# Moving strip loads to GpSimd's queue, reordering the first x and weight loads, and merging the softmax reciprocals in a hybrid decoder layer

**Profile.** How to read it: one execution, slowest core, us unless ns; L and a number is a source line. 1 busy time by engine, 2 the same in 40 slices (tenths; PEclk the granted TensorE clock), 3 DMA queues, 4 the chain that set the end, 5 groups by cost and what they waited for, 6 DMA issues and landing times.

```text
span 3294.7 us, 55308 instructions; the slowest of 8 cores (3271.7 to 3294.7 us)
## 1 busy us (share of the span) xinstructions
PE 3139.7 (95%) x20347; PEld 1806.2 (55%) x20347; DVE 1390.0 (42%) x2201; ACT 1308.0 (40%) x2150; POOL 268.2 (8%) x427
## 2 busy tenths in 40 slices
PE   5899998999788899999999999999999999999999
PEld 2344443444555566666666665444566666665444
DVE  4354542443899944444444444000144444442000
ACT  4335442345889842234444444000144444441000
POOL 1123220000000013310000000000000000000000
PEclk8999999999999999999999999999999999999999
DMA  8443438021877455544444444667344444464654
GB/s 190 129 153 126 131 101 154 27 72 37 239 203 210 165 134 162 176 108 78 77 73 73 74 87 84 166 138 148 82 74 74 74 76 77 78 109 92 139 129 94
DMA packets 124085, 380.01 MB, mean 115 GB/s; under 512 B 15408, under 2 KB 65968, under 8 KB 105392
## 3 DMA queue, kind: packets, MB, share of 16 engines
q0 software_dynamic: 29792, 185.22, 30.6%
q1 hardware_dynamic: 94032, 191.26, 19.2%
HBM read 473.06 MB, written 67.51 MB: 164 GB/s over the span
## 4 chain that ended last, share of the span: by engine, by line
PE 83%; DMA 6%; DVE 4%; issue 3%; ACT 3%; SPq 1%; DVEq 0%; ACTq 0%; POOL 0%; POOLq 0%
PE pp L1422 36%; PE pp L1435 18%; PE pp L1399 6%; PE pp L531 5%; PE pp L523 5%; PE pp L555 3%; PE pp L545 3%; DMA raw<-strip 3%; PE pp L1058 2%; ACT PT L1102 2%; PE pp L1040 2%; DMA xr<-xT 1%; DMA wub<-w_up 1%; DVE PT L1136 1%; DVE PT L1150 1%
## 5 line engine op out<-in xcount | busy, mean ns | idle before, releaser
L1422 PE MATMUL pp<-H,wub 128*128 128x343 bf16 x8448 | 1239.2, 310 | 13.2 <-DMA wub<-w_up 8.8
L1422 PEld LDWEIGHTS pp<-H,wub 128*128 128x128 bf16 x8448 | 824.6, 98 | 427.6 <-issue 14.4
L1475 ACT ACTIVATE uy<-pp 128x343 f32<-128x343 f32 x528 | 241.9, 458 | 959.2 <-PE pp L1422 941.3
L1435 PE MATMUL pp<-gT,wdb 128*128 128x512 bf16 x2816 | 610.0, 380 | 4.7 <-DVE rt L1538 4.7
L1525 DVE SCALAR_TENSOR_TENSOR uy<-uy,sb_cw,uy 128x1024 f32<-128x1024 f32 x176 | 226.1, 1285 | 661.7 <-ACT uy L1477 661.7
L1435 PEld LDWEIGHTS pp<-gT,wdb 128*128 128x128 bf16 x2816 | 275.9, 98 | 338.2 <-issue 7.3
L1477 ACT ACTIVATE uy<-pp,sb_cb,sb_cw 128x343 f32<-128x343 f32 x528 | 334.4, 633 | 0.0
L1102 ACT ACTIVATE PT<-pp,sb_bias 128x1024 bf16<-128x1024 f32 (+1 forms) x320 | 310.9, 1059 | 38.2 <-PE pp L1040 37.5
L1538 DVE TENSOR_TENSOR rt<-pp,rt 128x512 f32<-128x512 f32 x64 | 44.2, 692 | 560.7 <-PE pp L1435 539.0
L1058 PE MATMUL pp<-vh,PT 128*128 128x129 bf16 x2368 | 191.3, 220 | 45.7 <-DVE PT L1150 26.4
L1528 DVE SCALAR_TENSOR_TENSOR uy<-uy,sb_cw,uy 128x1024 f32<-128x1024 f32 x176 | 226.1, 1285 | 19.1 <-DVE uy L1525 0.9
(11 more groups left out here) (118 smaller groups left out, 2439.7 us busy)
## 6 DMA issues: line engine op xcount, KB each, us to landing
wub<-w_up POOLq DMA_DIRECT2D x88, 1024.0 KB, 9.3
wdb<-w_down POOLq DMA_DIRECT2D x32, 1408.0 KB, 10.8
xr<-xT SPq DMA_DIRECT2D x64, 512.0 KB, 8.4
xt<-xto SPq DMA_DIRECT2D x48, 343.0 KB, 3.6
x_s<-x1r POOLq DMA_DIRECT2D x24, 686.0 KB, 5.1
rt<-x_s SPq DMA_DIRECT2D x32, 514.5 KB, 5.4
out<-rt SPq DMA_DIRECT2D x32, 512.0 KB, 11.2
mrow<-mk_s SPq DMA_DIRECT2D x8, 1920.0 KB, 9.5
```

Source lines behind the costliest of these rows:

```text
L1422: ins = pe.matmul(ps[b][:, 0:CH], wub[x % 2][:, gv, dc, :], H[:, dc, CH * c:CH * c + CH], start=(dc == 0), stop=(dc == 15))
L1435: ins = pe.matmul(ps[6 + v % 2][:], wdb[y % 2][:, j, :], gT[:, j, 512 * c:512 * c + 512], start=(j == 0), stop=(j == NJ - 1))
L1475: act.activation(out=ub[i][gv][:, CH * c:CH * c + CH], in_=ps[b][:, 0:CH], func=AF.Copy).then_inc(s_ue, 1)
```

**Old kernel.**

| | before |
|---|---|
| median of 3 runs | 3303.1 us (3298.93 to 3470.36) |
| the profiled execution's own time | 3295.75 us |
| its span, slowest core (7) | 3294.7 us |
| spans of the eight cores | 3271.7 to 3294.7 us |
| PE, DVE, ACT, POOL busy | 95%, 42%, 40%, 8% of the span |
| chain that ended last | PE 83%, DMA 6%, DVE 4%, issue 3%, ACT 3%, SP's queue 1% |
| PE busy in the stretch 0 to 120 us | 73.0 us, granted clock 0.63 to 1.00 by stretches of 20 us |
| PE busy in the stretch 520 to 560 us | 28.5 us, granted clock 0.84 |

**Reference program.**

```python
def reference(x, ...):
    h = rms_norm(x, attn_norm_g)
    q, k, v, p = split(h @ w_in, [1024, 2048, 3072])        # D_MODEL 2048, 8 heads of 128
    q = rms_norm(heads(q), q_norm_g); k = rms_norm(heads(k), k_norm_g)
    a = moba_attention(q, k, heads(v), rel_bias)            # own block of 256 and the top 3 earlier blocks
    m = multiscale_pool(p, pool_w, pool_scale)              # windows 2, 4, 8, 16
    x = x + concatenate([a, m]) @ w_out
    x = x + conv_ffn(rms_norm(x, ffn_norm_g), w_up, conv_w, conv_b, w_down)   # D_FF 5632
    return x
# x: (4, 4096, 2048) float32
```

**Patch.** In stage 1 the norm of chunk 1 (x pieces 2 and 3) is planned behind unit 3, and x pieces 4 and 5 are asked for after units 9 and 12. Slab 1 waits for x piece 3 (`d_x[7]` at 32), as slab 2 did; slabs 2 and 3 follow it. The strip loads go from SyncE's queue to GpSimd's, which also loads the slabs; the strip steps begin at unit 20 in place of 8, and come every 8/3 units. Three tables (`gmask`, `own`, `corr`) are loaded after unit 112, not at the end of the list. For chunk 0, TensorE waits for the normalised rows a quarter at a time. In stage 2 the reciprocals of a block are one instruction in place of two, and the wait for DVE's first memsets stands in front of the first product with v.

```diff
-        plan_norm(1, ((2, 2, 3, 3), (4, 4, 5, 5)), (4, 6), ((4, 4, 5, 5), (6, 6, 7, 7)))
+        for i in (2, 3):
+            for p in range(4):
+                after(3, ("sq", i, p))
+                after(3, ("ss", i, p))
+            after(3, ("rs", i))
+        for p in range(4):
+            after(3, ("hn", 2, p))
+            after(4 + p // 2, ("hn", 3, p))
+        after(9, ("x", 4))
+        after(12, ("x", 5))
...
-        steps += [("w", 1), ("cp", 0), ("w", 2), ("w", 3)]
+        steps += [("cp", 0), ("w", 1), ("w", 2), ("w", 3)]
+        after(20, ("bl", 0))
         for j in range(40):
-            after(8 + 3 * j, ("bl", j))
-            after(10 + 3 * j, ("bs", j))
+            after(20 + 8 * (j + 1) // 3, ("bs", j))
+            if j < 39:
+                after(20 + 8 * (j + 1) // 3, ("bl", j + 1))
+        after(112, ("tables",))
...  prog_sp
-                elif st[0] == "bl":
-                    j = st[1]
-                    if j:
-                        sp.wait_ge(s_bs, j)
-                    sp.dma_start(out=raw[:], in_=strip_d[...]).then_inc(d_bl, 16)
-                elif st[0] == "late":
+                elif st[0] == "tables":
...  prog_pool
-                    elif x == 2:
+                    elif x == 1:
                         pool.wait_ge(d_x[7], 32)
+                elif st[0] == "bl":
+                    j = st[1]
+                    if j:
+                        pool.wait_ge(s_bs, j)
+                    pool.dma_start(out=raw[:], in_=strip_d[...]).then_inc(d_bl, 16)
...  prog_pe, stage 1
-                        pe.wait_ge(s_hn, 8 * (c + 1))
+                        if kq:
+                            pe.wait_ge(s_hn, 8 * (c + 1))
                         for dc in range(16):
+                            if kq == 0 and dc % 4 == 0:
+                                pe.wait_ge(s_hn, 5 + dc // 4)
...  stage 2, steps
-                for b in range(2):
-                    late.setdefault(min(m + 1, NP - 1), []).append(("nr", slot_end[m], m, b))
+                late.setdefault(min(m + 1, NP - 1), []).append(("nr", slot_end[m], m))
...  stage 2, prog_pe
-            pe.wait_ge(s_vz, 6)
+                    if m == 0:
+                        pe.wait_ge(s_vz, 6)
-                                pe.wait_ge(s_nr, 4 * f - 2 + 2 * (t // 2))
+                                pe.wait_ge(s_nr, 3 * f - 1 + t // 2)
...  stage 2, prog_dve
-                    dve.wait_ge(s_pv, m + b)
-                    dve.reciprocal(out=rec[f % 2][:, 2 * b:2 * b + 2], in_=acc[:, b, :, 128]).then_inc(s_nr, 1)
-                    dve.wait_ge(s_nr, 4 * f + 2 * b + 1)
-                    dve.tensor_tensor(out=on[f % 4][:, 2 * b:2 * b + 2, :], ...).then_inc(s_nr, 1)
+                    dve.wait_ge(s_pv, m + 1)
+                    dve.reciprocal(out=rec[f % 2][:].rearrange("p (b t) -> p b t", b=2), in_=acc[:, :, :, 128]
+                                   ).then_inc(s_nr, 1)
+                    dve.wait_ge(s_nr, 3 * f + 1)
+                    for b in range(2):
+                        dve.tensor_tensor(out=on[f % 4][:, 2 * b:2 * b + 2, :], ...).then_inc(s_nr, 1)
```

More of the change, by code:

```diff
@@ L412, in prog_sp @@
                                      in_=vst[vn % 2][:].rearrange("p h t d -> p h (t d)")).then_inc(d_vst[vn % 2], 16)
-                elif st[0] == "bl":
-                    j = st[1]
-                    if j:
-                        sp.wait_ge(s_bs, j)
-                    sp.dma_start(out=raw[:], in_=strip_d[j // 5, :, 384 * (j % 5):384 * (j % 5) + 384]).then_inc(d_bl, 16)
                 elif st[0] == "bs":
@@ L478, in prog_pool @@
                     pool.tensor_copy(out=hnO[:, :, HW * s:HW * s + HALO], in_=hnX[:, :, 512 - HALO:512]).then_inc(s_cp, 1)
+                elif st[0] == "bl":
+                    j = st[1]
+                    if j:
+                        pool.wait_ge(s_bs, j)
+                    pool.dma_start(out=raw[:], in_=strip_d[j // 5, :, 384 * (j % 5):384 * (j % 5) + 384]).then_inc(d_bl, 16)
                 elif st[0] == "sp":
@@ L1062, in prog_pe @@
                     _, g, r = st
-                    pe.wait_ge(s_nr, 8 * g + 8)
+                    pe.wait_ge(s_nr, 6 * g + 6)
                     ring_free(r)
@@ L1158, in prog_dve @@
                 elif st[0] == "nr":
-                    _, f, m, b = st
-                    dve.wait_ge(s_pv, m + b)
-                    if f >= 4 and b == 0:
+                    _, f, m = st
+                    dve.wait_ge(s_pv, m + 1)
+                    if f >= 4:
                         dve.wait_ge(s_tp, (f - 4) // 2 + 1)
-                    dve.reciprocal(out=rec[f % 2][:, 2 * b:2 * b + 2], in_=acc[:, b, :, 128]).then_inc(s_nr, 1)
-                    dve.wait_ge(s_nr, 4 * f + 2 * b + 1)
-                    dve.tensor_tensor(out=on[f % 4][:, 2 * b:2 * b + 2, :], in0=acc[:, b, :, 0:128],
-                                      in1=rec[f % 2][:, 2 * b:2 * b + 2].unsqueeze(2).to_broadcast([128, 2, 128]),
-                                      op=ALU.mult).then_inc(s_nr, 1)
+                    dve.reciprocal(out=rec[f % 2][:].rearrange("p (b t) -> p b t", b=2), in_=acc[:, :, :, 128]
+                                   ).then_inc(s_nr, 1)
+                    dve.wait_ge(s_nr, 3 * f + 1)
+                    for b in range(2):
+                        dve.tensor_tensor(out=on[f % 4][:, 2 * b:2 * b + 2, :], in0=acc[:, b, :, 0:128],
+                                          in1=rec[f % 2][:, 2 * b:2 * b + 2].unsqueeze(2).to_broadcast([128, 2, 128]),
+                                          op=ALU.mult).then_inc(s_nr, 1)
                 elif st[0] == "tc":
```

**Estimate beforehand.** TensorE was taken to bound the kernel nearly everywhere; 27 us at the start, 9 at the turn, 2 for tables and smaller strip waits, and zero for the reciprocal made 38 off 3301: 3263 us, likely 3248 to 3286.

**Outcome.** The kernel now needs 0.66% less time.

The changed kernel takes 3280.45 us (median of 7 runs, 3273.59 to 3762.56) against 3300.64 us before (7 runs). The ratio is 0.9934, with a 95% interval of 0.992 to 0.9948: 0.66% faster, some 22 us, within 2%. The profiled execution took 3274.61 us, its span is 3273.6 us on core 1, and the spans of the eight cores run from 3250.6 to 3273.6 us.

What follows compares the result with a forecast made beforehand.

Steps and rivals of the forecast that it cites:

- the two places: Stage 1, where TensorE loses time: the start (38 us lost before unit 16) and the turn to the pooling units (11.5 us wait).
- The start: Stage 1 before unit 16: slab 1 behind x and a later first strip bring unit 16 near 99 us, 27 us earlier.
- The first strip: Stage 1 start: ScalarE stands 18.7 us at this strip, holding up k's norms; moving it behind unit 20 helps the start.
- The turn and the small waits: Turn to the pooling units: 9 us back from strips on GpSimd's queue, 2 more for tables and smaller strip waits.
- GpSimd's queue: Strip loads at the turn: each stands behind at most one slab and is asked for earlier against its use; 9 us back.
- The reciprocal: Stage 2 blocks: one reciprocal goes, but the first half must wait for the last pair; zero, within 6 us.
- The other side: Strips wait behind slabs, second scaling laid bare in 31 blocks: 55 us given, 3330 us; slower by over 2%: 0.02.

**Why the prediction came out high on the gain.**

The forecast was 3263 us, 38 less, within 3248 to 3286; measured were 3280 us and a gain of some 22. The direction and the two places were right. The main cause of the gain is the order of the first loads: with x pieces 2 and 3 ahead of slab 1, and nothing else changed, unit 16 (a unit is 16 matmuls; unit 16 is the first that gives v) started 13.2 us earlier, of the 18.0 us that the whole change brings there.

- **The start, 27 us expected, 18.0 measured: the term that was most off.** The forecast set unit 16 near 99 us in place of 125.6 on core 7, the latest core before. The mean over the cores went from 122.7 to 104.7, on core 7 to 107.5. So 2.9 of the 9 missing are the choice of core, and the rest is the place of unit 16. That x piece 3 lands near 50 us was right: slab 1, which waits for it, was asked for at 51.2 us on core 1. The forecast named slab 1's arrival as all that stays lost. On core 1 TensorE is without a unit for 14.4 us, from 43.8 to 58.2 us; in that gap stand, one after another, eight squares of x on ScalarE (8.0 us) and their sums, and the slab's first quarter comes only 0.72 us after them. Asking for the slab earlier does not help: with its wait for x taken away, unit 16 came 6.1 us later. After the gap unit 4 takes 5.41 us against 3.62 for the next. The granted clock of TensorE was 0.59 from 46 to 58 us, when it had only sums to do, and 0.50 from 58 to 60, where unit 4 starts: that is 1.2 GHz, the lower of the two levels. And units 8 and 16 wait 0.73 and 2.08 us more. None of these was in the sum.
- **The wait by quarters, left out of the sum.** The change also lets TensorE begin chunk 0 when a quarter of its normalised rows is there; the forecast gave this no term. Unit 0 starts at 25.8 us on average, 29.4 before and 29.5 with the order of the loads alone. With that order alone units 4 and 12 come 2.1 and 1.8 us later than with the whole change, so some 1.8 of the 18.0 us may be due to this wait; another 3.0 come behind unit 12, where the first strip held ScalarE. The wait was not tried by itself, and this split is not shown.
- **The first strip.** The forecast read 18.7 us of the chain at the first strip as a loss that its removal would end. With the strips moved and nothing else, unit 16 came only 3.7 us earlier. On core 7 k's eviction waited 11.7 us for a store of k, as it had before (11.5), and TensorE had stood only 2.1 us for ScalarE behind the strip. The chain gives the whole transfer that ended last; what TensorE loses to it alone was far less.
- **The turn and the small waits, 11 us expected, 9.9 measured, by another split.** The turn is the stretch from the first pooling unit to the first q unit. The forecast gave 9 us to the strips and 2 to the tables and the smaller strip waits. With the strips alone the turn took 149.4 us, with the tables alone 148.3, before 148.0, with all 141.5. Taking the strips away uncovers DVE's wait for the table `corr` (TensorE then waits 9.7 us), and loading the tables early leaves ScalarE's wait for the strips (10.0 us). With both gone a third wait shows: TensorE stands 0.2 to 3.3 us (2.3 on average) for the pooling weights, the last load in GpSimd's queue behind the slabs, and it stood for them on no core before. That the total came close to 11 is in part luck: the other 3.4 us lie between unit 16 and the pooling units, and the strips alone bring them (403.4 against 407.7).
- **GpSimd's queue.** That a strip in the slabs' own queue stands behind at most one slab was right: its longest transfer at the turn took 16.7 us. Given back to SyncE's queue at the same places, the strips cost 6.1 us, with a wait of 11.0 us at the turn on core 7. The Trainium skill (DMA: Bandwidth & Descriptors, section "Queues, rings and completion order") says that each DMA engine goes round between the queues that have work, a packet at a time. The trace agrees as far as it goes: in 13 us with a strip on SyncE's queue beside a slab, 376 packets of that queue moved and 512 of GpSimd's. Such a strip took 12.8 and 15.5 us, nearly as long as one behind a slab in GpSimd's queue (16.4), and one ahead of the slab there took 4.0. The same page (section "Rules for kernel authors") says that spreading DMAs over issuing engines doesn't help bandwidth; nothing here speaks against it, and the 6.1 us go with the strips' place among the slabs.
- **The reciprocal, zero within 6 us expected, 5.0 us lost.** The forecast saw that the first half of a block can no longer be divided before the last pair ends, and set the saved reciprocal against it. Two reciprocals of 0.16 us became one of 0.18; DVE's wait ahead of it grew from 4.3 to 19.6 us, and the attention from 369.8 to 374.8. With two reciprocals put back it took 370.4. The 0.14 us saved in a block stand against 0.48 us more of waiting (15.3 us in 32 blocks), and 5 us of that reach the stage's end; the forecast had weighed the two as equal.
- **The other side.** The strongest way to a slower kernel had every strip of the turn waiting a slab's time and the second scaling laid bare, 55 us given; its own terms, four times 14 us and 31 times 0.43 us, make 69. Single strips did wait 16 us, but TensorE stood behind them at the turn for 2.1 us at most; the second half came true in small.

**What to carry to other kernels.**

A chain of waits names only the wait that ended last: before counting its length as a gain, look for what each engine behind it waits for at the same time, since at the turn two waits of 10 us lay under each other and removing either alone gained nothing, and a third of 2.3 us came out from under both. Where a merged instruction saves a fraction of a microsecond on an engine with slack, ask first what it must now wait for: here 0.14 us saved per block made the engine wait half a microsecond more in each. A load that others wait on in order is best asked for where its bytes are ahead of the bulk loads in the same queue.

**What the runs showed of the hardware.**

In this kernel the time of a small load under bulk loads depended on its place among them. A strip of 192 KB took 4.0 us from issue to use ahead of a slab in the same queue, 16.4 us behind one, and 12.8 to 15.5 us on the other queue beside slabs. The table `corr`, of 32 KB, took 2.9 us on core 7 before, where it was issued after the slabs had landed, and 12.9 us there with slabs in flight (the strips moved and nothing else).

The part of the run that the change doesn't touch took between 2097.9 and 2103.6 us on average over the cores in eight kernels, so that 5 us of a stage could be told from its own stretch but not from the whole time of a few runs.
